# Reciprocal square roots on VectorE from an integer first guess, in a two-block transformer kernel

### What does this kernel compute?

```python
def rmsnorm(x, w):
    xf = x.astype(jnp.float32)
    y = xf * lax.rsqrt(jnp.mean(xf * xf, axis=-1, keepdims=True) + EPS)   # EPS = 1e-6
    return (y * w.astype(jnp.float32)).astype(x.dtype)
```

### What does the change do?

Sqrt on ScalarE goes everywhere. The mean of squares is formed with a constant factor, its bits are read as an integer, and a line in that integer gives a first guess of the reciprocal root. Two polynomial steps make it exact enough. All is done by VectorE, in one form for a single column (scalars taken from columns) and one for several columns. The preloads of Sqrt go, or become preloads of Silu.

```diff
+LIFT, GUESS, ROOT_A, ROOT_B, ROOT_C = 604.502674307037, float(0x5f3759df - 400000 - 2 ** 31), -3.1485361147, 4.4564852943, -15.9796525875
...
-    def rstd(dst, n, width):
-        m_ = st[:, 48:48 + width]
-        ve.op(v.tensor_scalar, m_, dst, 1.0 / n, EPS, ALU.mult, ALU.add, after=[ac.now()])
-        ac.op(a.activation, dst, m_, ACT.Sqrt, after=[ve.now()])
-        ve.op(v.reciprocal, dst, dst, after=[ac.now()])
-        ve.op(v.tensor_tensor, m_, m_, dst, ALU.mult)
-        ve.op(v.tensor_tensor, m_, m_, dst, ALU.mult)
-        ve.op(v.tensor_scalar, m_, m_, -0.5, 1.5, ALU.mult, ALU.add)
-        ve.op(v.tensor_tensor, dst, dst, m_, ALU.mult)
+    def root_column(dst, m_, t_):
+        ve.op(v.tensor_scalar, dst.bitcast(I32), m_.bitcast(I32), -0.5, GUESS, ALU.mult, ALU.add)
+        ve.op(v.tensor_scalar, t_, dst, dst, m_, ALU.mult, ALU.mult)
+        ve.op(v.tensor_scalar, t_, t_, ROOT_A, t_, ALU.add, ALU.mult)
+        ve.op(v.tensor_scalar, dst, t_, ROOT_B, dst, ALU.add, ALU.mult)
+        ve.op(v.tensor_scalar, t_, dst, dst, m_, ALU.mult, ALU.mult)
+        return ve.op(v.tensor_scalar, dst, t_, ROOT_C, dst, ALU.add, ALU.mult)
+
+    def root_columns(dst, m_, t_):
+        ve.op(v.tensor_scalar, dst.bitcast(I32), m_.bitcast(I32), -0.5, GUESS, ALU.mult, ALU.add)
+        ve.op(v.tensor_tensor, t_, dst, dst, ALU.mult)
+        ve.op(v.tensor_tensor, t_, t_, m_, ALU.mult)
+        ve.op(v.scalar_tensor_tensor, t_, t_, ROOT_A, t_, ALU.add, ALU.mult)
+        ve.op(v.scalar_tensor_tensor, dst, t_, ROOT_B, dst, ALU.add, ALU.mult)
+        ve.op(v.tensor_tensor, t_, dst, dst, ALU.mult)
+        ve.op(v.tensor_tensor, t_, t_, m_, ALU.mult)
+        return ve.op(v.scalar_tensor_tensor, dst, t_, ROOT_C, dst, ALU.add, ALU.mult)
+
+    def rstd(dst, m_, t_, n, marks):
+        ve.op(v.tensor_scalar, m_, dst, LIFT / n, LIFT * EPS, ALU.mult, ALU.add, after=marks)
+        return root_columns(dst, m_, t_)
...
     def rstd_steps(c0, n, squared, name):
         dst, m_, a_, b_, t_ = (st[:, c:c + 1] for c in (c0, c0 + 1, c0 + 2, c0 + 3, c0 + 4))
-        lifted = ve.op(v.tensor_scalar, t_, a_, 1.0 / n, EPS, ALU.mult, ALU.add, after=[squared[0]])
-        rooted = ac.put(a.activation, dst, b_, ACT.Sqrt, scale=1.0 / n, bias=t_, after=[lifted, squared[1]])
-        ve.op(v.tensor_scalar, m_, b_, 1.0 / n, t_, ALU.mult, ALU.add, after=[squared[1]])
+        ve.op(v.tensor_scalar, t_, a_, LIFT / n, LIFT * EPS, ALU.mult, ALU.add, after=[squared[0]])
+        ve.op(v.tensor_scalar, m_, b_, LIFT / n, t_, ALU.mult, ALU.add, after=[squared[1]])
         yield name
-        ve.op(v.reciprocal, dst, dst, after=[rooted])
-        ve.op(v.tensor_scalar, t_, dst, dst, m_, ALU.mult, ALU.mult)
-        ve.op(v.tensor_scalar, t_, t_, -0.5, 1.5, ALU.mult, ALU.add)
-        return ve.op(v.tensor_tensor, dst, dst, t_, ALU.mult)
+        return root_column(dst, m_, t_)
...
             p_ = end // self.per
-            preload(ACT.Sqrt)
             chains = [last_chain(0, self.summed[p_, 0])]
             to(chains[0], "rooted" if root_first else "added")
             self.up(end, 1)
             fetch_next(1)
-            preload(ACT.Silu)
...
         root, lifted = few[:, 24 + first:28], few[:, 28 + first:32]
-        ve.op(v.tensor_scalar, lifted, root, 1.0 / 512, EPS, ALU.mult, ALU.add, after=[ac.now()])
-        rooted = ac.put(a.activation, root, lifted, ACT.Sqrt, after=[ve.now()])
+        squared = ac.now()
         yield
-        ve.op(v.reciprocal, root, root, after=[rooted])
-        for _ in range(2):
-            ve.op(v.tensor_tensor, lifted, lifted, root, ALU.mult)
-        ve.op(v.tensor_scalar, lifted, lifted, -0.5, 1.5, ALU.mult, ALU.add)
-        ve.op(v.tensor_tensor, root, root, lifted, ALU.mult)
+        rstd(root, lifted, few[:, 32 + first:36], 512, [squared])
...
-        preload(ACT.Sqrt)
+        preload(ACT.Silu)
```

More of the change, by code:

```diff
@@ L669, in build @@
     onorm = at("onorm", 20544, 2048)[:].rearrange("p (a n) -> p a n", a=2)
[L671 to L679, removed]
     tables, loaded = sb("tables", [P, 24]), [-1]
@@ L1136, in norm_ahead @@
             ac.op(a.activation, xnb[:, t4 % 2], x_tile(t4), ACT.Square, accum_out=ss[:, t4:t4 + 1], after=[(s_x, 32)])
-        known, turned = rstd_in(ss, st[:, 4:8], D), {}
+        known, turned = rstd(ss, st[:, 4:8], st[:, 8:12], D, [ac.now()]), {}
         pe.wait(params)
@@ L1272, in root_q @@
             qs["reduced"] = ve.op(v.tensor_reduce, qss, sq.rearrange("p (h f) -> p h f", f=HD), AX, ALU.add, after=[squared])
-            rstd_in(qss, qtmp, HD)
+            rstd(qss, qtmp, few[:, 88:88 + nq], HD, [])
         def weigh_q():
@@ L1293, in norm_k @@
             ve.op(v.tensor_reduce, kss, krot.rearrange("p (n f) -> p n f", f=HD), AX, ALU.add)
-            rstd_in(kss, ktmp, HD)
+            rstd(kss, ktmp, few[:, 80:88], HD, [])
             ve.op(v.tensor_tensor, k4, k4, bc(kss.rearrange("p (t g) -> p t g", g=2), 3, HD), ALU.mult)
@@ L1945, in joint_out @@
         c1 = from_banks(LAT, 1, gain, sets[1], ready[LAT], 0, early, 3)
-        to(c1, "rooted")
-        preload(ACT.Silu)
         to(c1, "turn")
@@ L2409, in second @@
             chain[1] = gated_on(1, done, ysb[:, 1, :], [(1, tokens(xh_f, 1), tokens(xl_f, 1))], ready)
-            to(chain[1], "rooted")
-            preload(ACT.Silu)
             to(chain[1], "turn")
@@ L3409, in moe_first @@
         ve.op(v.tensor_tensor, ss, st[:, 0:4:2], st[:, 1:4:2], ALU.add, after=[ac.now()])
-        rstd(ss, D, 2)
+        rstd(ss, st[:, 8:10], st[:, 10:12], D, [])
         routed["out", 0] = ve.op(v.scalar_tensor_tensor, cat[:, 0, :], x[:, LAT, 0, :], ss[:, 0:1], prow[:, 0, :], ALU.mult, ALU.mult)
@@ L3658, in build @@
             ac.op(a.activation, xn, x[:, LAT, tt, :], ACT.Square, accum_out=ss, after=[ve.now()])
-            rstd(ss, D, 1)
+            rstd(ss, st[:, 8:9], st[:, 10:11], D, [ac.now()])
             ve.op(v.scalar_tensor_tensor, cat[:, tt, :], x[:, LAT, tt, :], ss, prow[:, 0, :], ALU.mult, ALU.mult)
```

### What did one profiled run look like?

The page is one execution under the profiler, slowest core; times in us unless marked ns, Lnnn a source line. Parts: engine busy times, 40 slices in busy tenths (PEclk is TensorE's granted clock), DMA queues, the critical chain, the costliest instruction groups (busy, mean ns, idle before and its releaser), DMA issues.

```text
span 2711.8 us, 32147 instructions
## 1 busy us (share of the span) xinstructions
PE 2595.5 (96%) x12922; PEld 2114.9 (78%) x12922; DVE 2123.4 (78%) x2511; ACT 1486.7 (55%) x1665; POOL 109.3 (4%) x145
## 2 busy tenths in 40 slices
PE   7999998999999899998999999999999999999997
PEld 4777677887777778877888777888888888888886
DVE  4576577787567578778787757899999999999997
ACT  4342374346354353365534437677677676767674
POOL 4023100000001200000000000000000000000000
PEclk9999999999999899998999989999999999999999
DMA  7543556886553059732597440799999999999994
GB/s 268 202 162 123 195 179 210 303 304 233 171 184 129 1 204 323 280 137 94 189 321 258 144 147 9 291 375 357 355 363 367 353 366 365 365 352 368 366 363 186
DMA packets 290442, 675.24 MB, mean 249 GB/s; under 512 B 16726, under 2 KB 113158, under 8 KB 271344
## 3 DMA queue, kind: packets, MB, share of 16 engines
q1 hardware_dynamic: 285152, 664.35, 67.4%
q0 software_dynamic: 4272, 7.72, 1.1%
q10 hardware_dynamic: 864, 1.06, 0.1%
HBM read 671.98 MB, written 1.10 MB: 248 GB/s over the span
## 4 chain that ended last, share of the span: by engine, by line
PE 82%; DVE 10%; ACT 5%; DMA 1%; issue 1%; SPq 0%; POOL 0%; ACTq 0%; DVEq 0%; POOLq 0%
PE psum L556 23%; PE psum L558 22%; PE psum L557 22%; PE psum L76 8%; DVE wslot_r L566 2%; PE psum L396 1%; PE psum L1570 1%; PE psum L1714 1%; PE psum L3116 1%; PE psum L2143 1%; DVE cacc L76 1%; ACT whi_r L76 1%; DVE dslot_r L566 1%; DMA first<-in_w_mod 1%; PE psum L3172 1%
## 5 line engine op out<-in xcount | busy, mean ns | idle before, releaser
L566 DVE TENSOR_TENSOR wslot_r<-wslot,whi_r 128x2048 fp32r<-128x2048 f32 (+1 forms) x114 | 255.5, 2251 | 56.6 <-ACT whi_r L76 56.2
L556 PE MATMUL psum<-whi_r,xhi_r 128*128 128x512 f32 (+1 forms) x752 | 294.5, 392 | 4.5 <-DVE xlo_r L566 2.7
L558 PE MATMUL psum<-whi_r,xlo_r 128*128 128x512 f32 (+1 forms) x752 | 289.5, 385 | 0.0
L557 PE MATMUL psum<-wslot_r,xhi_r 128*128 128x512 f32 (+1 forms) x736 | 282.6, 384 | 0.0
L76 ACT ACTIVATE whi_r<-wslot 128x2048 fp32r<-128x2048 f32 (+1 forms) x114 | 212.6, 1878 | 39.6 <-DMA wslot<-in_w_up 11.4
L566 DVE TENSOR_TENSOR wslot_r<-wslot,arena_r 128x2048 fp32r<-128x2048 f32 x85 | 193.9, 2287 | 18.7 <-ACT arena_r L3075 17.8
L566 DVE TENSOR_TENSOR wslot_r<-wslot,wide_r 128x2048 fp32r<-128x2048 f32 x83 | 189.5, 2288 | 17.6 <-ACT wide_r L3075 16.6
L566 DVE TENSOR_TENSOR ring_r<-ring,wide_r 128x2048 fp32r<-128x2048 f32 x84 | 191.7, 2287 | 14.6 <-ACT wide_r L3075 13.9
L566 DVE TENSOR_TENSOR ring_r<-ring,arena_r 128x2048 fp32r<-128x2048 f32 x84 | 191.5, 2287 | 13.7 <-ACT arena_r L3075 13.3
L3075 ACT ACTIVATE arena_r<-wslot 128x2048 fp32r<-128x2048 f32 x85 | 162.1, 1917 | 68.5 <-PE psum L558 43.1
L3075 ACT ACTIVATE arena_r<-ring 128x2048 fp32r<-128x2048 f32 x84 | 160.7, 1918 | 69.9 <-PE psum L558 51.0
(11 more groups left out here) (540 smaller groups left out, 6298.9 us busy)
## 6 DMA issues: line engine op xcount, KB each, us to landing
wslot<-in_moe_w_gate SPq DMA_DIRECT2D x29, 2048.0 KB, 8.0
ring<-in_moe_w_down SPq DMA_DIRECT2D x29, 2048.0 KB, 8.3
dot<-in_w_dots SPq DMA_DIRECT2D x112, 512.0 KB, 5.8
wslot<-in_moe_w_up SPq DMA_DIRECT2D x28, 2048.0 KB, 8.7
ring<-in_moe_w_up SPq DMA_DIRECT2D x28, 2048.0 KB, 8.8
ring<-in_moe_w_gate SPq DMA_DIRECT2D x27, 2048.0 KB, 8.3
wslot<-in_moe_w_down SPq DMA_DIRECT2D x27, 2048.0 KB, 8.3
dslot<-in_w_mod SPq DMA_DIRECT2D x42, 1024.0 KB, 4.9
```

Source lines behind the costliest of these rows:

```text
L556: t.matmul(out_, hi, w_hi, start=start, stop=False)
L557: t.matmul(out_, hi, w_lo, start=False, stop=False)
L558: return t.matmul(out_, lo, w_hi, start=False, stop=stop)
L566: return v.tensor_tensor(one_pass(lo), src, one_pass(hi), ALU.subtract)
```

### What were the times without the change?

| what | value |
|---|---|
| timed runs | 2720.35, 2720.79 and 2712.34 us, median 2720.35 us |
| profiled execution, its span | 2711.8 us |
| PE (matmul) busy | 2595.5 us, 96% |
| DVE (VectorE) busy | 2123.4 us, 78% |
| ACT (ScalarE) busy | 1486.7 us, 55% |
| chain that ended last | PE 82%, DVE 10%, ACT 5%, DMA 1%, issue 1% |
| mean granted TensorE clock | 0.976 |

### What did the forecast say?

The prediction took matmuls as the bound (PE busy 2595.5 of 2711.8 us), with a ScalarE and VectorE chain deciding at the seams. It summed -10.6 + 6.0 + 0.8 to about -4 us and predicted 2716 us, from 2706 to 2724.

### Did it help?

Run time stayed within half a per cent, up by 0.27%.

The kernel became slower: a median of 2727.3 us against 2720.57 us, a ratio of 1.0027 with a 95% interval of 1.0017 to 1.0037, that is +6.7 us and outside the forecast range of 2706 to 2724 us. A second measurement of the change gave 1.0033 (1.0018 to 1.0047).

What follows compares the result with a forecast made beforehand.

Steps and rivals of the forecast that it cites:

- The price of one chain: Column chain on the path: seven dependent VectorE operations after the change, say 1.85 us against 1.3 us, 0.5 us longer.
- The number of chains: Seams between two products: about twelve longer column chains counted on the path, so 6 us added.
- the forms of several columns: Wide root on VectorE: nine operations, costing 0.4 us more at each of two places on the path, 0.8 us.
- The gain: About eight ScalarE table loads on the chain, 10.2 us, and 0.4 us for two scan-mixer roots: 10.6 us saved.
- The table loads off the path: ScalarE: about half of 60 loads of 1.28 us exist for the root; most lie behind long weight work, costing nothing.
- The other side: Column chains cost 1.2 us more on fourteen places, half the loads covered: 2732 us; slower by over 0.3%, chance 0.08.
- the class within 0.3%: Whole kernel: time within 0.3% of before, chance 0.65, beside 0.27 for faster and 0.08 for slower.

### Why was the prediction wrong?

**The main cause.** The reciprocal root of one column became a longer row of dependent VectorE operations, and this costs more than the removed table loads give. A kernel without the loads (a straight line stands in place of ScalarE's Sqrt), but with VectorE's old chain length, ran at 0.9974 of the time before; the change runs at 1.0027. The 0.53% between them, 14 us, come with the longer work; the loads are worth 7 us. Leaving one polynomial step out of the new column form (four operations behind the mean instead of six) brought the same 0.24% below before, though its table loads were just those of the change, and two operations more than in the change brought 1.0075. Not all of it is time in the chains: among executions with a mean granted TensorE clock of 0.973 to 0.975 the loads are worth 3 us (2720.7 us before against 2717.3 without them) and the longer work costs 9 us (2726.2 with the change), and the rest goes with the clock, which was lower with the change (0.972 in the median, 0.974 before, 0.975 with the loads gone). Whether the longer chains bring the lower clock is not shown; with two operations more it was 0.973.

**The price of one chain was right.** I estimated 1.85 us for a column chain against 1.3 us, 0.5 us longer. The trace shows 1.82 us where it was 1.42, and 1.83 where it was 1.31. The page "VectorE: DVE Perf Modes" of the Trainium skill, in its section on the TRN2 errata, gives a fixed cost per instruction, by whose formula for a float32 addition, (N+151)/0.96 ns, an operation on one column takes 158 ns, as an estimate. The trace agrees for operations without column scalars (0.16 us), while each scalar taken from a column adds about 0.06 us here (0.22 and 0.28 us).

**The number of chains was the step that failed.** I took twelve of the thirty column chains as lying on the path, and so 6 us, with 0.8 us for the forms of several columns, and put the granted clock at nothing. The runs say 14 us, or 9 us at equal clock. At 0.4 to 0.5 us a chain that is the worth of some thirty, or some twenty. The slope from four operations behind the mean to eight, 27 us for 1.20 us a chain, is the worth of 22. The chain that ended last, of one profile each, shows why twelve was too few: roots of 11 column chains stand on it before, of 12 with four operations behind the mean, of 16 with the change's six and of 26 with eight, so a longer chain comes onto the path at more places. The 16 are worth 6.4 to 8 us at 0.4 to 0.5 us each, close to the 9 us; the rest of the 14 us goes with the lower clock, and its cause stays open. The mistake was to count on the path of before. That path holds for the lengths of before. At 440 us the chain that ended last ran past a first tile's column chain:

```profile
438.39 0.12 PE psum L76
438.51 0.71 ACT ysb L76
439.22 1.81 ACT ld_hi_r L76
```

(the chain that ended last, before). It was a near thing, as ScalarE had waited for the columns there too (timeline of ScalarE, before):

```profile
437.88 1.35 ACT L76 ACTIVATE ysb<-x,st 128x512 f32<-128x512 f32 x2 [0.92 <-DVE st L76]
```

With the longer chain all its eight operations are on the path:

```profile
438.28 0.16 DVE st L79
...
440.02 0.23 DVE st L79
...
440.92 0.71 ACT ysb L79
441.63 1.82 ACT ld_hi_r L79
```

(the chain that ended last, after). ScalarE's rounding of the next weights (441.63) stands behind its scaling of the rows (440.92), and VectorE's split of these weights waits 0.95 us for the rounding, until 443.47. So a first tile's chain delays the weight splits of the products that were to hide it.

**The gain was probably too high.** I took eight loads on the path, 10.2 us, and 0.4 us of roots. With the loads gone alone the kernel gained 7 us (2 to 12), so that 10.6 us is not excluded; at equal clock it was 3 us. One of the two scan mixers gave back more than its pair of loads. Timeline of ScalarE in the second layer, before:

```profile
927.83 0.63 ACT L76 ACTIVATE ysq<-wslot 128x512 f32<-128x512 f32 x1 [8.23 <-DVE wslot L76]
...
929.05 1.28 ACT L76 ACT_TABLE_LOAD   x1
930.35 0.20 ACT L76 ACTIVATE few<-few 128x2 f32<-128x2 f32 x1
930.57 1.28 ACT L76 ACT_TABLE_LOAD   x1
...
944.67 3.71 ACT L76 ACTIVATE whi_r<-wslot 128x2048 fp32r<-128x2048 f32 x2 [4.37 <-DVE wslot L76]
```

and after:

```profile
933.57 0.63 ACT L79 ACTIVATE ysq<-wslot 128x512 f32<-128x512 f32 x1 [8.23 <-DVE wslot L79]
...
946.06 3.71 ACT L79 ACTIVATE whi_r<-wslot 128x2048 fp32r<-128x2048 f32 x2 [4.37 <-DVE wslot L79]
```

From the squares of the scan's output to the weights behind it: 16.84 us before, 12.49 after, a gain of 4.4 us. TensorE's wait behind the pair became 2.9 us shorter, for the two loads and the root between them (2.8 us); the other 1.4 us go with its clock. Timeline of TensorE, before and then after:

```profile
933.37 2.08 PE L76 MATMUL psum<-kT,qT 64*128 64x512 f32 x4 [4.41 <-ACT Pj L76]
```

```profile
936.16 1.13 PE L79 MATMUL psum<-kT,qT 64*128 64x512 f32 x4 [1.47 <-ACT Pj L79]
```

Before, TensorE had stood idle for 4.41 us, and from 933.37 to 937.20 us its granted clock was 0.50, the level of 1.2 GHz; after, it had been idle for 1.47 us, and the clock of the same matmuls was 1.00, that of 2.4 GHz. This second part is not sure: in another execution of the change the four matmuls took 1.93 us behind the same 1.47 us, and the stretch was 3.3 us shorter than before. In the first layer the same pair brought under 1 us, because TensorE had waited for it only 0.70 us (timeline of TensorE, before):

```profile
285.91 1.13 PE L76 MATMUL psum<-kT,qT 64*128 64x512 f32 x4 [0.70 <-ACT Pj L76]
```

The longer wide root cost nothing there: from the squares to the second turned softmax behind them it is 15.19 us before (280.38 to 295.57), 14.43 with the change (280.90 to 295.33), and just as much, 14.43 (286.67 to 301.10), with the loads gone and VectorE's wide root as before.

**The table loads off the path.** I expected that most of the loads cost nothing, and this held. 42 loads of 1.283 us went, 54 us of ScalarE's time, and without them alone the kernel gained 7 us. At 433 us, for one, the load stood ahead of waits of 2.11 and 0.92 us for VectorE's column chain; after the change ScalarE waits 5.21 us for that chain. The page "ScalarE activation tables: per-element evaluation and per-set limits" of the Trainium skill, in "What a function is on this engine", gives 1283 ns for a load between two sets, and the trace agrees to the nanosecond. The page "ScalarE: Activation LUTs" of the Trainium skill, in "What ACT_TABLE_LOAD costs", gives about 2.66 us for a switch of sets, these 1283 ns and about 1380 ns of draining. No such draining shows in this trace: in the rows of the second layer above, the root begins 0.02 us after the end of the load at 929.05, and the next load 0.02 us after the root.

**The other side.** I gave slower by over 0.3% a chance of 0.08, with chains 1.2 us longer on fourteen places and half of the loads covered, 2732 us. The change was measured at +0.27% and +0.33%, about that bound, but only half of this mechanism came: much of the loads' time was covered, while a chain became 0.4 to 0.5 us longer and not 1.2, with 0.16 to 0.28 us an operation and 0.02 to 0.03 us between two. I had given the class within 0.3% a chance of 0.65, and the first measurement lies in it; that is luck, as I expected it on the other side of zero.

### What carries over to other kernels?

Price a swap of an engine's work on both engines: what leaves ScalarE is worth only what the chain was waiting for (7 of 54 us here), and what comes to VectorE can delay what waits for it, also where the chain looks hidden (as at 440 us). A chain of one-column operations costs by their number, so count operations (0.16 us each here) and scalars taken from columns (0.06 us each); here two of them less, or more, moved the whole kernel by 0.3 to 0.5%. When a chain gets longer, count its places anew instead of on the path of before: here they went from 11 to 16. Where kernels differ by so little, compare executions with the same granted clock as well: that made 9 us of 14 here.

### What was not expected of the hardware?

Two executions of one and the same kernel, the change, had spans of 2722.8 and 2734.7 us. PE was busy for 2599.5 us in the one and 2613.7 us in the other, at mean granted TensorE clocks of 0.975 and 0.969. The row of the second:

```profile
PE 2613.7 (96%) x12922; PEld 2131.3 (78%) x12922; DVE 2143.3 (78%) x2595; ACT 1421.0 (52%) x1576; POOL 109.3 (4%) x145
```

That is 12 us between two profiles of the same program, more than the change is worth. One pair of profiles (2711.8 and 2722.8 us) would have given the change +11 us where the medians say +6.7.
